# A hybrid decoder step: 40 cache pages per layer copied from SyncE's queue in two earlier stages instead of from ScalarE's

**Profile.** One profiled execution on the slowest core, in us unless ns is written; L12 is line 12 of the kernel. 1 busy time (PEld: TensorE's weight loads), 2 busy tenths in 40 slices (PEclk: granted clock), 3 DMA queues, 4 the chain that ended last, 5 costly groups with the idle time before them and its releaser, 6 DMA issues. The chain is left out here.

```text
span 2840.9 us, 44115 instructions
## 1 busy us (share of the span) xinstructions
PE 2551.6 (90%) x17236; PEld 2090.8 (74%) x17236; DVE 880.2 (31%) x1853; ACT 567.9 (20%) x1180; POOL 235.9 (8%) x328
## 2 busy tenths in 40 slices
PE   6996999785898999999969969997769899999997
PEld 4884888655866888888758758885559488888885
DVE  2651333564432301000119323336554421110003
ACT  0112333344200300000110233324432011000002
POOL 0510000000400000000106000000003010000000
PEclk8998999897867999999979989998969599999998
DMA  5654777260003134032057357763300022431310
GB/s 186 184 148 122 227 228 232 93 235 2 1 23 98 45 108 122 8 89 60 0 156 209 91 171 229 233 189 145 149 2 23 9 90 65 128 89 30 89 30 32
DMA packets 348205, 310.50 MB, mean 109 GB/s; under 512 B 61985, under 2 KB 339618, under 8 KB 343514
## 3 DMA queue, kind: packets, MB, share of 16 engines
q1 hardware_dynamic: 307624, 280.97, 32.8%
q10 hardware_dynamic: 40370, 26.67, 3.3%
HBM read 297.71 MB, written 51.72 MB: 123 GB/s over the span
## 5 line engine op out<-in xcount | busy, mean ns | idle before, releaser
L2272 PE MATMUL psum<-xT,up_ring 128*128 128x272 f32 x2048 | 470.3, 392 | 0.0
L2272 PEld LDWEIGHTS psum<-xT,up_ring 128*128 128x128 f32 x2048 | 389.1, 190 | 80.3
L2291 PE MATMUL psum<-ff,HT 128*128 128x272 f32 x1536 | 353.6, 392 | 0.0
L2291 PEld LDWEIGHTS psum<-ff,HT 128*128 128x128 f32 x1536 | 291.8, 190 | 60.2
L387 PE MATMUL psum<-xT,w_ring 128*128 128x272 f32 x1408 | 328.7, 397 | 4.7 <-PEq L162 4.0
L387 PEld LDWEIGHTS psum<-xT,w_ring 128*128 128x128 f32 x1408 | 270.6, 192 | 62.7 <-issue 4.7
L1016 PE MATMUL psum<-cst,cache 128*128 128x128 f32 x1600 | 208.8, 285 | 19.2 <-DMA cache<-in_cache_nsa_kv 12.9
L1016 PEld LDWEIGHTS psum<-cst,cache 128*128 128x128 f32 x1600 | 178.3, 145 | 42.5 <-DMA cache<-in_cache_nsa_kv 15.7
L2135 DVE SCALAR_TENSOR_TENSOR xT<-xT,psum 128x544 f32<-128x544 f32 (+1 forms) x42 | 24.2, 584 | 530.7 <-PE psum L2291 441.6
L1046 PEld LDWEIGHTS psum<-chunks,W 64*128 64x128 f32 x2304 | 132.5, 189 | 16.9 <-ACT st_sel L1126 11.7
L2337 DVE TENSOR_SCALAR ff<-psum 128x544 f32<-128x544 f32 x32 | 23.2, 724 | 378.7 <-PE psum L2272 378.7
(11 more groups left out here) (428 smaller groups left out, 2994.6 us busy)
## 6 DMA issues: line engine op xcount, KB each, us to landing
cache<-in_cache_nsa_kv SPq DMA_DIRECT2D x512, 192.0 KB, 3.0
up_ring<-in_w_up SPq DMA_DIRECT2D x32, 1024.0 KB, 5.4
HT<-in_w_down SPq DMA_DIRECT2D x12, 2048.0 KB, 10.1
w_ring<-in_w_in SPq DMA_DIRECT2D x20, 1024.0 KB, 6.9
v_dram<-in_cache_nsa_kv SPq DMA_DIRECT2D x288, 64.0 KB
W<-v_dram SPq DMA_DIRECT2D x16, 1024.0 KB, 7.5
p_sel<-v_dram SPq DMA_DIRECT2D x16, 1024.0 KB, 6.9
v_dram<-in_cache_nsa_kv ACTq DMA_DIRECT2D x224, 64.0 KB, 3.6
```

The lines of the kernel that those rows point to most:

```text
L2272: last = pe.matmul(psum[:, 2 * (t % 4) + h, 0:HALF], up_ring[:, g % 3, k, (t % 2) * P:(t % 2) * P + P], xT[:, k, half_of(h)], start=(k == ...
L2291: last = pe.matmul(psum[:, 2 * (t % 4) + h, 0:HALF], down[t % 3][:, k, :], f[:, k, half_of(h)], start=(k == 0), stop=(k == FT - 1))
```

**Old kernel.**

| | us |
|---|---|
| median of 3 executions | 2848.06 |
| lowest, highest | 2842.65, 2861.38 |
| the profiled execution | 2842.65 |
| its span, first to last instruction | 2840.9 |
| mean granted TensorE clock | 0.919 of full speed |

**Reference program.**

```python
past_s = tuple(jnp.take(cache_nsa_kv[l, :, :, c], page_table, axis=0).reshape(
    db, n_pages * page, ATT_KV_HEADS, HEAD_DIM) for c in range(4))   # k_cmp, v_cmp, k_sel, v_sel
...
k_cmp, v_cmp, k_sel, v_sel = [jnp.concatenate([past[c].astype(kv_new.dtype), kv_new[:, :, c]], axis=1)
                              for c in range(4)]
```

**Patch.** The ten batches of four pages in scores are gone, with the wait for them at the end of ScalarE's part. In conv SyncE issues 24 pages (three batches of 8), behind the compression loads and ahead of its wait for the five copies; in nat it issues the last 16 (two batches of 8) ahead of everything else. Both stages wait for their pages at their end, on a new semaphore each. `value_pages` now always takes batches of 8. Which pages are copied, their sizes and their destinations stay the same.

```diff
-PAGES_PROJ_SP, PAGES_PROJ_ACT, PAGES_SCORES = 144, 72, 40
+PAGES_PROJ_SP, PAGES_PROJ_ACT, PAGES_CONV, PAGES_NAT = 144, 72, 24, 16
 def value_pages(S, l, eng, kind, first, n, sem):
     io, half = S.io, NPG // 2
-    step = min(n, 8)
-    for f in range(first, first + n, step):
-        for j, page in enumerate(page_numbers(S, kind, f // NPG, f % NPG, step)):
+    for f in range(first, first + n, 8):
+        for j, page in enumerate(page_numbers(S, kind, f // NPG, f % NPG, 8)):
...
# conv_and_pool, SyncE
             compression_loads(S, l, sp, s)
+            value_pages(S, l, sp, mybir.EngineType.SP, PAGES_PROJ_SP + PAGES_PROJ_ACT, PAGES_CONV, s.values)
             sp.wait_ge(s.copied, 5)
...
             sp.wait_ge(s.cmp, 16 * 14)
+            sp.wait_ge(s.values, 16 * PAGES_CONV)
...
# natural_keys, SyncE
+            value_pages(S, l, sp, mybir.EngineType.SP, NB * NPG - PAGES_NAT, PAGES_NAT, s.pages)
             sp.wait_ge(s.copied_act, QT + 1)
             sp.wait_ge(s.copied_dve, QT + 1)
...
             sp.wait_ge(s.stored, 16 * (3 + NB))
+            sp.wait_ge(s.pages, 16 * PAGES_NAT)
...
# sample_scores, ScalarE
-                if u % 6 == 5 and u < 60:
-                    value_pages(S, l, act, mybir.EngineType.Activation, NB * NPG - PAGES_SCORES + 4 * (u // 6), 4, s.values)
...
-            act.wait_ge(s.values, 16 * PAGES_SCORES)
```

More of the change, by code:

```diff
@@ L716, in conv_and_pool @@
     names = ("turned", "copied", "stored", "mean", "centred", "squared", "var", "ln", "rstd", "normed", "swish", "linear",
-             "scaled", "pointwise", "out", "zero", "misc", "cmp")
+             "scaled", "pointwise", "out", "zero", "misc", "cmp", "values")
     with stage(nc, "conv", *names) as (block, s):
@@ L845, in natural_keys @@
     kvn = sb("kv_rows", [P, QT, 6 * P], ctx=ctx)
-    with stage(nc, "nat", "turned", "copied_act", "copied_dve", "gates", "stored", "values", "zero", "placed") as (block, s):
+    with stage(nc, "nat", "turned", "copied_act", "copied_dve", "gates", "stored", "values", "zero", "placed", "pages") as (block, s):
         @block.gpsimd
@@ L946, in sample_scores @@
              "comp", "half", "added", "carried", "kept", "zero", "swish", "p_added", "pe_h", "p_swish", "p_second", "p_kept",
-             "kc", "kc_act", "kc_dve", "cmp_scored", "values", "loaded0", "loaded1", "loaded2")
+             "kc", "kc_act", "kc_dve", "cmp_scored", "loaded0", "loaded1", "loaded2")
     with stage(nc, "scores", *names) as (block, s):
```

**Outcome.** Slower: a run takes 1.6% more time than it did.

The changed kernel takes 2897.45 us, median of 4 runs (2894.18 to 2900.02), against 2849.73 us before over the runs of the same session. The ratio is 1.0163, with a 95% interval from 1.0127 to 1.0199: slower by 36 to 57 us. The profiled execution took 2896 us, 53.5 us more than the one before.

A forecast was written before the change was run, and what follows sets the result against it. It took TensorE (busy 90%) to bound the kernel, with SyncE setting the ends of conv and nat after the change. 15.6 + 13.7 + 2 x 8.4 less 2 gave +44 us on 2848.06: 2892, stated as 2890 us, range 2870 to 2914.

The forecast's parts named there:

- TensorE bound in scores, ScalarE's issues off its path: Scores: TensorE's matmuls bind, ScalarE's batches end 1.6 us before it is needed; removal gives back 2 us, at most 3.1.
- Rival 2: Scores: each of 20 ScalarE batches holds TensorE back 2.7 us, so removal gives 54 us: 2840 us; chance 2%.
- What a page costs: SyncE's queue: 0.75 us per page, 0.8 us per batch's numbers; 24 pages take 18.7 us, 16 take 12.2 us.
- Conv: Conv: 24 pages ahead of the stores outlast 3.9 and 5.7 us of slack, adding 15.6 and 13.7 us by layer.
- Nat: Nat: 13.2 us to SyncE's first store in place of 4.79 us, adding 8.4 us per layer.
- The slow clock in nat is covered: Nat: transposes at 1.2 GHz stretch 4.79 us to at most 9.6, still under the 13.2 us to the first store.
- Scores, start, at nothing with 3 us either way: Start of scores: the clock is already 1.2 GHz, so a longer pause costs nothing, 3 us either way.
- Rival 4: Start of scores: the slow clock lasts longer, a loss of 7 us per layer: 2904 us; chance 5%.
- Rival 1, covered: Conv and nat: SyncE's issues hide under compute, so the time is about 2845 us; chance 4%.
- Rival 3, a queue that backs up: Conv: pages issue as slowly as behind the weight loads, 12.2 us more per layer: 2914 us; chance 10%.

The follow-up runs named there:

- after: The changed kernel itself, in its first profiled execution: 2896 us, 53.5 us more than the profiled execution of the original kernel.
- in_proj: Against the original kernel, the same 40 pages per layer leave scores for proj, 24 on SyncE and 16 on ScalarE: 2848.75 us, ratio 0.9994.
- two_parts: Against the changed kernel, each page of conv and nat is copied in two transfers of 64 tokens: 2950.16 us, one run.
- conv8: Against the original kernel, 8 pages per layer go to conv, 32 stay with ScalarE in scores, none in nat: 2840.92 us, one run.
- behind: Against the changed kernel, the pages of conv and nat stand behind SyncE's stores instead of ahead of them: 2896.43 us, one run.
- conv_only: Against the changed kernel, the 16 pages of nat go back to ScalarE in scores, 24 stay in conv: 2878.80 us, ratio 1.0112.
- second trace: The changed kernel, unedited, measured and profiled once more: 2895.27 us, ratio 1.0158.

**Why the prediction was right, and where it was off.**

It gave 2890 us, from 2870 to 2914, and slower with 93%. Measured were 2897.45 us, 47.7 us above before where the sum had 44.

- *TensorE bound in scores, ScalarE's issues off its path*: right. The steady part kept its matmuls, and taking the pages away gave back 1.7 us in after (1.5 and 1.2 us in in_proj), against the 2 taken and the 3.1 as the bound. The bound mixes two kinds of row: 2.2 us is a weight-load row of the first layer, 0.9 us a matmul row of the second. Weight-load rows alone give 2.2 and 1.5 us before, and they fell to 0.7 and 0.6 us in after, by 2.4 us together. Rival 2 (ScalarE in the way) asked for 2.3 us a batch and is out.
- *What a page costs*: right in kind, a little low. 24 pages took 19.16 us where the sum had 18.7, and 16 took 12.75 us where it had 12.2. That the price is per issue was assumed; two_parts shows it.
- *Conv*: +15.2 and +14.2 us against 15.6 and 13.7. The slack of 3.9 us, the stores behind the pages and the switch to an end set by SyncE were all as described; conv8 shows the slack as a bend. The stores themselves went faster, 2.6 us in place of 2.9.
- *Nat*: +9.2 and +9.1 us against 8.4. This term was mis-sized by 0.7 to 0.8 us a layer. Its first page went out 0.97 us after the stage's start where 0.8 was taken, and the pages took 12.75 us: 13.97 us to the first store in place of 13.2. That the first 4.8 us of the stage cover part of it is shown by behind, which lost 7.4 us with that cover, the later landing and the slow transposes. (The prediction also says that nothing covers what is added ahead of nat's stores; its own sum, with the 4.79 us, is the one that held.)
- *The slow clock in nat is covered*: right for the full change. The price if the cover is gone is 1.5 to 1.9 us, shown by conv_only and conv8. The prediction bounded it only by 9.6 us.
- *Scores, start, at nothing with 3 us either way*: the spread was taken too small. Over ten traces that part lasts from 22.9 to 29.7 us with the same instructions. Rival 4 (+7 us in each layer because of the longer pause) did not come: 25.8 and 25.9 us, and 23.4 and 23.3 us in the second trace. If anything this part gets shorter: it lasts 22.9 to 26.2 us, 24.2 on average, in the twelve instances with pages in conv, and 23.7 to 29.7 us, 26.9 on average, in the eight without. Why is open.
- *Rival 1, covered*: what it says holds in proj (in_proj) and for the larger part of a batch of eight in conv (conv8), and not for the other pages.
- *Rival 3, a queue that backs up*: no. Behind the compression loads an issue took 19.16 / 24 = 0.80 us with its number loads, not the 1.5 us of the row behind the weight loads.

The rule of the Trainium skill (DMA: Bandwidth & Descriptors, Issuing engines are not separate DMA queues) that issue time is usually small beside the transfer gave about no change. The runs show 0.49 us for the issue of a 64 KB page, beside 2.1 us from issue to landing (the page of after), and 0.75 us from one page to the next. What decides is the sum of these, once it stands ahead of a barrier without cover. Of its first half, that the issuing engine makes no difference to the transfers, these runs are no test.

**What to carry to other kernels.**

A queue that looks idle has only as much room as the stage around it leaves behind its last issue: read the wait between that issue and the barrier (3.9 us here), divide by the time of one issue on that queue (0.75 us, and 0.8 us more for the numbers of each batch), and move no more than that, or move the work to a stage whose wait is longer (26.9 us at the end of proj, in which in_proj put 24 issues). Count issues, not bytes, at sizes like these (32 and 64 KB), and read their time where the transfer engines are as busy as they will be. Look at the next stage too: here a conv that ended late cost nat another 1.5 to 1.9 us by the clock, as soon as nothing covered it. And take what a cheap-looking move relieves from the waits that it would remove: here 1.7 us came back, against 48 us of issue without cover.

**What the runs showed of the hardware beyond what was expected.**

- TensorE's granted clock changes the length of untouched stretches from one execution to the next: guv takes 15.1 us at 0.97 and 22.3 to 22.7 us at 0.55 to 0.56, and the start of scores 22.9 to 29.7 us. A comparison of two single executions of this kernel is uncertain by some 10 us for this alone, while conv and nat of the changed kernel repeated within 0.5 us, but for one conv with 1.9 us.
- The transposes of nat ran at 1.00 behind 1.6 us of idle time in eight of eight stages, and began at half the clock behind 2.57 us in conv8 as behind 16.23 us in conv_only.
- The time of an issue depends on how full the transfer engines are. A small store (4 KB) held its queue for 1 us while their share was 0.99, and for 0.25 us when they had room, on one queue as on two. A mean over both (0.60 us) forecasts neither.
